# Second-layer SSD score, Gram and decay work moved from the projection stage into the attention loop

## What was changed

In layer 1, `ssd_scores`, `ssd_decays` and ScalarE's `decays` of chunks 0 and 1 leave the projections and run at steps 0 and 3 of the attention loop, at the end of the step's side work. The Gram products and the mix of chunk 0 leave the projections for step 1; those of chunk 1 go from step 3 to step 5. The outputs go from steps 1 and 4 to steps 2 and 6, and the norm from step 5 to step 7. No operation is added or dropped, and layer 0 is as it was.

```diff
--- before.py
+++ after.py
@@ -535,7 +535,7 @@
 
         gsel = con("gsel").rearrange("p (s d) -> p s d", s=2)
 
-        SCAN_GRAM, SCAN_OUT, SCAN_NORM = 3, [1, 4], 5
+        SCAN_SEG, SCAN_GRAM, SCAN_OUT, SCAN_NORM = [0, 3], [1, 5], [2, 6], 7
 
         FWD_NEXT = {2: 3, 3: 0, 0: 1}
         REV_NEXT = {3: 2, 2: 1, 1: 0}
@@ -804,18 +804,15 @@
                 sum_steps(1)
                 w = tile(384)
                 hy_product(1, w, 0)
-                ssd_scores(1, 0)
                 hy_product(1, w, 1)
                 turn_xbc(1)
                 hy_product(1, w, 2)
                 tile_ends(S)
-                ssd_grams(1, 0)
                 turn_qk(1)
                 w = tile(384)
                 states(1, 0)
                 hy_product(1, w, 3)
                 states(1, 1)
-                ssd_scores(1, 1)
                 hy_product(1, w, 4)
                 states(1, 2)
                 hy_product(1, w, 5)
@@ -824,11 +821,14 @@
 
             def scan(i):
 
-                if i == SCAN_GRAM:
-                    ssd_grams(1, 1)
                 for b in range(2):
+                    if i == SCAN_GRAM[b]:
+                        ssd_grams(1, b)
                     if i == SCAN_OUT[b]:
                         ssd_outputs(1, b)
+                for b in range(2):
+                    if i == SCAN_SEG[b]:
+                        ssd_scores(1, b)
 
             def turn_qk(layer):
                 for b in range(NB):
@@ -1720,15 +1720,12 @@
                     more_steps()
                     hy(0)
                     silu(3)
-                    decays(1, 0)
                     hy(1)
                     turned_xbc()
                     hy(2)
                     turn_qk(1)
-                    hy(3)
-                    hy(4)
-                    decays(1, 1)
-                    hy(5)
+                    for ch in range(3, 6):
+                        hy(ch)
 
             def decays(layer, b):
                 for r in range(2):
@@ -1776,6 +1773,9 @@
                         take_copy(pt[:, i % 2, 0:hi - lo], lambda o: o[:, 0:hi - lo])
                     if i + 2 < len(us):
                         exponents(i + 2)
+                    for b in range(2):
+                        if layer == 1 and i == SCAN_SEG[b]:
+                            decays(1, b)
 
             def hyena(layer, i):
                 ns = seqs_out(layer)
@@ -2073,11 +2073,14 @@
 
             def scan(i):
 
-                if i == SCAN_GRAM:
-                    ssd_mix(1, 1)
                 for b in range(2):
+                    if i == SCAN_GRAM[b]:
+                        ssd_mix(1, b)
                     if i == SCAN_OUT[b]:
                         ssd_sums(1, b)
+                for b in range(2):
+                    if i == SCAN_SEG[b]:
+                        ssd_decays(1, b)
                 if i == SCAN_NORM:
                     ssd_norm(1)
 
@@ -2231,12 +2234,10 @@
                 convolve_xbc(1, 2)
                 convolve_xbc(1, 3)
                 decay_sums(1)
-                ssd_decays(1, 0)
                 convolve_hy(1, 0)
                 dve.wait_ge(a_free, marks["xsb", 1])
                 weigh(1, 0)
                 convolve_hy(1, 1)
-                ssd_mix(1, 0)
                 take_keys()
                 for b in range(NB):
                     if b:
@@ -2244,8 +2245,6 @@
                     if b < 2:
                         convolve_hy(1, b + 2)
                     take_states(1, b)
-                    if b == 1:
-                        ssd_decays(1, 1)
 
             def take_keys():
 
```

## What the kernel has to compute

```python
def ssd_chunked(xh, dt, a, bh, ch, h0, want_y):
    ...
    la = jnp.cumsum((dt * a).reshape(shp + (nh,)), axis=2)
    w_end = jnp.exp(la[:, :, -1:] - la)
    states = jnp.einsum('bcshn,bcshp->bchpn', bc, xdt * w_end[..., None])
    ...
    seg = la[:, :, :, None] - la[:, :, None, :]
    decay = jnp.exp(jnp.where(lower, seg, -jnp.inf))
    scores = jnp.einsum('bclhn,bcshn->bclsh', cc, bc)
    y_diag = jnp.einsum('bclsh,bcshp->bclhp', scores * decay, xdt)
    y_off = jnp.einsum('bclhn,bchpn->bclhp', cc, jnp.moveaxis(h_start, 0, 1)) * jnp.exp(la)[..., None]
    return (y_diag + y_off).reshape(b, seq_len, nh, hp), h_last
```

## The kernel as it stood

| | us |
|---|---|
| median of 3 runs | 1838.29 |
| lowest to highest | 1832.15 to 1839.09 |
| the profiled execution's own time | 1838.29 |
| its span in the profile | 1836.4 |

### One profiled run, no edit

How to read it: one execution, slowest core, us unless ns; L and a number is a source line. 1 busy time by engine, 2 the same in 40 slices (tenths; PEclk the granted TensorE clock), 3 DMA queues, 4 the chain that set the end, 5 groups by cost and what they waited for, 6 DMA issues and landing times.

```text
span 1836.4 us, 21714 instructions
## 1 busy us (share of the span) xinstructions
PE 1728.2 (94%) x9160; PEld 951.7 (52%) x9160; DVE 547.0 (30%) x1360; ACT 258.5 (14%) x597; POOL 32.3 (2%) x45
## 2 busy tenths in 40 slices
PE   5999988788999999999999879999999989998998
PEld 2444544555777777777657545343434433433443
DVE  2305766543322244210136754031101010101012
ACT  3121142222000000000023322010001100100010
POOL 0001000000000000000010000000000000000000
PEclk8899989899999999999999999999999999999999
DMA  9321532135655578653222039999999999999997
GB/s 346 111 80 36 191 129 92 47 108 177 217 201 184 172 261 297 204 209 105 79 82 81 1 107 365 320 355 382 393 389 393 389 393 389 393 387 393 386 394 289
DMA packets 227392, 437.46 MB, mean 238 GB/s; under 512 B 9688, under 2 KB 79704, under 8 KB 227160
## 3 DMA queue, kind: packets, MB, share of 16 engines
q1 hardware_dynamic: 227288, 435.99, 65.8%
HBM read 434.92 MB, written 1.05 MB: 237 GB/s over the span
## 4 chain that ended last, share of the span: by engine, by line
PE 71%; SPq 16%; DVE 6%; DMA 4%; issue 2%; ACT 1%; POOL 0%; POOLq 0%; DVEq 0%; ACTq 0%
PE bank L1276 17%; PE bank L568 14%; SPq L1488 13%; PE bank L1289 8%; PE bank L1147 8%; PE bank L1210 4%; PE bank L1154 4%; SPq L1496 3%; DMA mem<-in_moe_w_down 2%; PE bank L1217 2%; DMA mem<-in_w_ada 2%; DVE mem L1914 2%; PE bank L717 2%; PE bank L604 1%; PE bank L880 1%
## 5 line engine op out<-in xcount | busy, mean ns | idle before, releaser
L1147 PE MATMUL bank<-mem,X 128*64 128x512 f32 (+1 forms) x1536 | 318.0, 561 | 0.7 <-issue 0.7
L1276 PE MATMUL bank<-mem 128*128 128x256 f32 x1408 | 313.1, 381 | 1.5 <-ACT mem L1593 1.5
L1276 PEld LDWEIGHTS bank<-mem 128*128 128x128 f32 x1408 | 267.6, 191 | 50.8 <-issue 14.4
L568 PE MATMUL bank<-mem 128*128 128x512 f32 (+1 forms) x720 | 266.7, 528 | 6.4 <-DVE mem L2330 4.1
L1593 ACT ACTIVATE mem<-bank 128x512 f32<-128x512 f32 (+3 forms) x214 | 100.5, 485 | 767.9 <-PE bank L1276 446.6
L568 PEld LDWEIGHTS bank<-mem 128*128 128x128 f32 x720 | 139.8, 197 | 126.1 <-issue 117.4
L1147 PEld LDWEIGHTS bank<-mem,X 128*64 128x64 f32 x1536 | 104.6, 137 | 177.4 <-issue 170.0
L1914 DVE TENSOR_TENSOR GATE<-GATE,bank 128x256 f32<-128x256 f32 (+1 forms) x72 | 23.8, 359 | 479.1 <-ACT GATE L1593 479.1
L1289 PE MATMUL bank<-mem 128*128 128x512 f32 x352 | 158.1, 592 | 0.0
L1210 PE MATMUL bank<-mem,GATE 128*64 128x512 f32 x640 | 144.5, 593 | 1.2 <-DMA mem<-in_moe_w_down 1.2
L1593 ACT ACTIVATE GATE<-bank 128x256 f32<-128x256 f32 (+2 forms) x120 | 41.2, 371 | 528.7 <-PE bank L1147 367.6
(11 more groups left out here) (252 smaller groups left out, 1220.8 us busy)
## 6 DMA issues: line engine op xcount, KB each, us to landing
mem<-in_moe_w_gate SPq DMA_DIRECT2D x80, 1024.0 KB, 15.0
mem<-in_moe_w_up SPq DMA_DIRECT2D x80, 1024.0 KB, 14.7
mem<-in_moe_w_down SPq DMA_DIRECT2D x40, 2048.0 KB, 16.5
mem<-in_w_ada SPq DMA_DIRECT2D x24, 1024.0 KB, 6.2
mem<-in_w_ada SPq DMA_DIRECT2D x10, 2048.0 KB, 8.5
mem<-in_ffn_w_gate SPq DMA_DIRECT2D x20, 1024.0 KB, 5.4
mem<-in_ffn_w_up SPq DMA_DIRECT2D x20, 1024.0 KB, 8.1
mem<-in_ffn_w_down SPq DMA_DIRECT2D x20, 1024.0 KB, 10.5
```

Of the source, the lines that this page charges most:

```text
L568: last = mm(o, lhsT(k), rhs(k), start=(k == 0), stop=(k == KD - 1))
L1147: last = mm(o[64 * h:64 * h + 64, 0:n], xe[:, k, 0:64], gu[:, k, :, n // 2 * h:n // 2 * h + n // 2], start=k == 0, stop=k == KD - 1)
L1276: last = mm(TILE_BANKS[n % 3][:, 256 * w:256 * w + 256], gu[:, k, w, f * P:f * P + P], ht[:, k, 256 * J:256 * J + 256], k == 0, k == KD - 1)
```

## Expected

It took TensorE to bound the end of the projections and a chain between engines, VectorE fullest, the attention loop. 4.5 us saved against 4.5 us lost left 1838 us, range 1832 to 1843, no measurable change.

## Timing with the edit

Run time went up by 0.64%.

| | us |
|---|---|
| before, median of 5 runs | 1837.77 |
| before, lowest to highest | 1832.15 to 1839.09 |
| after, median of 5 runs | 1849.97 |
| after, lowest to highest | 1846.23 to 1851.3 |
| ratio after to before | 1.0064, 95% interval 1.0045 to 1.0084 |

The kernel became slower by about 12 us. The page's totals hardly show where: VectorE, ScalarE and GpSimd are as busy as before, TensorE alone has 10 us more with the same 9160 matmuls.

What follows compares the result with a forecast made beforehand.

Steps and rivals of the forecast that it cites:

- What the projections give back: End of layer 1's projections: sixteen score matmuls, chunk 0's Gram matmuls and a wait for a bank go, 4.5 us saved.
- What the moved work costs in the loop: Attention loop: 7.05 us more on VectorE, about 2.5 us absorbed in its idle time, so the loop grows by 4.5 us.
- TensorE's moved matmuls fit its idle time: Attention loop: TensorE's 4 us of moved matmuls fit into its idle time there.
- The way to a slower end: Attention loop: nothing absorbed, added ring steps hold scores back by a microsecond or so in each of five steps: 1846 us.

Runs made afterwards that it cites:

- the kernel with the first, too long filling: Changed kernel plus 11 and 9 filling matmuls of 128x512 in TensorE's two long waits, which they outlasted: 1851.69 us, ratio to before 1.0073.
- the kernel with fitted filling: Changed kernel plus 23, 6 and 17 filling matmuls of 128x128 ahead of the second scores, at step 2 and between chunk 1's outputs: 1842.25 us, ratio to before 1.0022.

## Review

### Why the prediction was wrong: 7 us lost to the half clock, and a loop 8 us longer without it

The main cause of the 12 us: the change put two waits of TensorE into the attention loop, each for a PSUM bank that VectorE holds, and behind them the granted clock was at half, 1.2 GHz. That cost 7.1 us; the other 4 to 5 us are what the loop lost besides, less what the projections gave back. The loop grew from 70.2 to 86.0 us, the projections shrank from 37.4 to 33.0 us. Without the loss by the clock the added work and the new order still made the loop 8.0 to 8.7 us longer, where the prediction had 4.5 us.

**What the projections give back: right in size.** The prediction put 4.5 us on sixteen score matmuls, chunk 0's Gram matmuls and a short wait for a bank. The traces show 37.4 - 33.0 = 4.4 us.

**What the moved work costs in the loop: mis-sized.** The prediction counted 7.05 us on VectorE, masked subtractions and one mix, and let 2.5 us of it be absorbed in VectorE's idle time, for a loss of 4.5 us. The work itself was right: VectorE's busy time in the loop grew from 51.94 to 59.12 us. But with matmuls whose result nothing reads, set into the waits so that the clock stayed at 1.00 there, the loop still took 78.9 us, 8.7 over before. With the moved work at the end of each step as well it took 78.3 us, 8.0 over before. VectorE's idle time in the loop did not shrink: 18.3 us before, 20.0 us with the waits filled. These two lines, before and with the filled waits, show it (us, busy us of TensorE, its weight loads, VectorE, ScalarE, GpSimd, then the clock):

```profile
1018.70:1088.95 70.25, 53.29 (x352) 37.86 (x353) 51.94 (x154) 27.35 (x67) 3.38 (x4) 0.93 0.09 31
```

```profile
1007.30:1086.30 79.00, 67.36 (x481) 52.19 (x482) 58.97 (x181) 29.44 (x72) 3.38 (x4) 0.96 0.08 28
```

VectorE's work alone does not explain these 8 us, though the sizes are alike. A filled kernel that left out 4.4 us of it (three of four heads in the masked subtractions and in chunk 0's mix) had a loop 2.7 us shorter, and 0.6 us of that was the clock. The growth sits in two places. The stretch up to the second pair of scores, in which chunk 0's sums wait for VectorE, took 9.16 us against 3.56 before; the one that chunk 1's mix and outputs have moved into took 11.36 us against 6.13. Between them the loop won back 2.2 us. How the 8 us divide into VectorE's work and the order in which the banks are taken is not settled.

**TensorE's moved matmuls fit its idle time: not everywhere.** Over the whole loop there was room. But chunk 1's sums, 1.8 us of the 4 us, landed in a stretch of 8.54 us that TensorE filled. With 1.5 us less VectorE work in it this stretch took 8.55 us.

**The half clock: a term the prediction lacked.** It added up busy and idle time and had no price for TensorE standing still. TensorE waited 5.2 us at step 0 of the loop for the bank that chunk 0's masked subtractions free, and 4.3 us at step 6 for one that chunk 1's mix frees. The clock fell within the first wait and was at 0.50 until about 1037 us, with TensorE busy nearly all the time once it ran again, and behind the second wait until 1061 us. The loop after the change, as a line like the two above:

```profile
1012.60:1098.60 86.00, 65.72 (x388) 47.09 (x389) 59.12 (x180) 29.43 (x71) 3.38 (x4) 0.80 0.07 25
```

Against the filled kernel's line VectorE's busy time is the same (59.12 and 58.97 us), and the loop is 7.0 us longer. Keeping TensorE at work in the waits, with nothing else changed, brought the loop from 86.0 to 78.9 us and the kernel from 1.0064 to 1.0022 times the time of before. The dip behind the first wait cost 4.4 us and the second 3.7 us (8.01 us of outputs, transposes and scores against 4.34 us at full clock); a later dip, which the kernel before has too, was 1.1 us cheaper in the changed kernel. By the Trainium skill, "TensorE: Matmul & The Clock Gate", Part 1, a gate lets through half the pulses of the 2.4 GHz clock unless TensorE was busy recently; the levels of 0.50 and 1.00 agree with that.

**The way to a slower end: right kind, too small.** The prediction named one: nothing absorbed, and the added steps in the banks that VectorE empties hold back the attention scores by a microsecond or so in each of five steps, with 1846 us. The holding back was real, but it came as two long waits and the kernel took 1850 us; the price of the clock was missing. Without it, in the filled kernel, the median was 1842.25 us.

The sum as the runs show it: in the loop 7.1 us for the half clock and 8.7 us for the rest, 15.8 us; the projections give back 4.4 us. That is 11.4 us. The two profiled executions also differ by 1.7 us less ahead of these stages and 1.8 us more behind them, which the change does not explain; their spans differ by 11.5 us, the medians by 12.2 us. With chunk 1's work alone moved the loop was 6.9 us longer, the projections gave back 1.8 us, and the kernel took 1.0042 (1.0023 to 1.0062) times the time of before.

What stays open: why the clock, once down, came back after 3 us in one place and 15 in another; how the 8 us divide; and how much the loop varies. Each loop time is one execution's. The filled kernel's was one of 1835.42 us, with a median of 1842.25 us and four of ten runs above 1846 us. The other filled kernel, with the moved work at the end of each step, agrees on a profile at its median: 78.3 us at 1841.23 us.

### What to carry to other kernels

Work may be moved out of a stage that one engine fills into one that looks half idle, but idle time inside a chain that runs round between engines need not be slack. Here VectorE was idle for 18.3 us of the loop, and 7.1 us more work for it, with the steps around it, made the loop 8 us longer at a restored clock. Nor is it lost time everywhere: where TensorE filled a stretch, 1.5 us of VectorE's work were free. When two engines share a ring of banks in order, write down for each new step which earlier bank it waits for and when the other engine reaches it; here one such wait stood in front of the attention scores. And price the waits of TensorE twice, once as waiting, once as the half clock behind them. Here that second price was 4.4 us behind a wait of 5.2 us, 3.7 behind one of 4.3, and about 3 and 0.2 behind two of 2.9 us. The 0.2 us was where VectorE was busy for 5.33 of the 5.50 us at half clock.

### What the runs showed of the hardware

A fall of the clock did not need a long wait right ahead of it. In the kernel with the first, too long filling TensorE was busy for all of 1015.4 to 1028.0 us, waited 1.4 us, and then ran 10.0 us at 0.50 while 9.82 us busy. In the kernel with fitted filling two waits of 1.07 and 0.71 us passed with the clock at 1.00.

The time at half clock varied, with TensorE busy nearly throughout: about 3 us before the change (1029 to 1032 us), and after it 8 us behind the second wait and 15 us behind the first (1021.8 to 1037.1 us, 14.64 of 15.34 us busy). So a wait's price can't be read from its length alone.
